# Queries of tiles 1 to 8 in whole score buffers, and the first attention tile scored between thirds of the last two gate products

## The diff under test

1. The queries of tiles 1 to 8 go into a score buffer each (both halves, 768 columns) instead of the two projection banks, and are signalled once. ScalarE copies a tile whole; the copy of the transposed queries of the tile before stands between two counts.
2. A gate product becomes three steps, one per third. Up to three counts follow each gate product, instead of two or three.
3. The four items of tile 0 are scored in the two transposing banks between thirds of gate products 6 and 7 (the last two), the A items by a product of 128 keys for all heads at once, with their divisions among them. Their probabilities go to buffers in `work`. The product of the sample's own keys (`EXTRA`) moves there as well.
4. The gate of tile 0 is loaded in two parts, the first behind gate product 6 and the last count.

The core of the diff:

```diff
-    return [("QK", i, j) for j in range(2 * chunks_of(i) if ITEMS[i][1] == "A" else 1)]
+    return [("QK", i, j) for j in range(2 * chunks_of(i) if ITEMS[i][1] == "A" and ITEMS[i][0] else 1)]
...
-    for i in range(1, len(ITEMS)):
+    at = [[] for _ in range(last[len(ITEMS) - 1] + 1)]
+    for i in range(FIRST_ITEMS, len(ITEMS)):
         units, before = score_steps(i), buffer_of(i)[1]
-        if before is None and first[i] < 2:
-            early += units
-            continue
         low = 0 if before is None else last[before] + 1
...
-    steps, waiting, mixes = [("DIVIDE", 0)] + early + [("EXTRA",)], [], []
+    steps, waiting, mixes = [], [], []
     for b, groups in enumerate(plan):
         steps += out[b] + masks[b] + [("ADD",) + s[1:] for s in out[b]]
         steps += scores[b]
         for i, g in groups:
-            if ITEMS[i][0] == 0 and g == 0 and i:
-                steps.append(("DIVIDE", i))
             steps.append(("PT", i, g))
...
-    return at % 2, same[at - 2] if at >= 2 else None
+    return at % 2, same[at - 2] if at >= 2 and (ITEMS[i][1] != "A" or at >= 4) else None
...
-        steps += [("QUERIES", t, 0)] + [("QUERIES", t, 1)] * (t < SMP) + [("QUERIES_T", t - 1)] + [("COUNT",)] * 2
+        steps += [("QUERIES", t, half) for half in range(halves(t))] + [("COUNT",), ("QUERIES_T", t - 1), ("COUNT",)]
     for f in range(KD):
-        if f == KD - 1:
-            steps += [("QK", 0, 0)]
-        steps.append(("GATE", f))
+        between = {KD - 2: [[("QK", 0, 0)], [("QK", 1, 0), ("DIVIDE", 0)], [("QK", 2, 0), ("DIVIDE", 1)]],
+                   KD - 1: [[("QK", 3, 0), ("DIVIDE", 2)], [("DIVIDE", 3), ("EXTRA",)], []]}.get(f, [[]] * 3)
+        for c in range(3):
+            steps += [("GATE", f, c)] + between[c]
         if f == 0:
             steps.append(("QUERIES_T", SMP))
-        steps += [("COUNT",)] * min(3 if f in (0, 3) else 2, SEARCH_STEPS - steps.count(("COUNT",)))
+        steps += [("COUNT",)] * min(3, SEARCH_STEPS - steps.count(("COUNT",)))
     assert steps.count(("COUNT",)) == SEARCH_STEPS
...
-        if s[0] in ("MEM", "INDEX", "GATE", "QK", "OUT", "EXTRA"):
+        first_qk = s[0] == "QK" and s[1] < FIRST_ITEMS
+        if s[0] in ("MEM", "INDEX", "QK", "OUT") and not first_qk:
             score[s] = u
             u += 1
-        if s[0] in ("KEYS", "QUERIES"):
+        if s[0] == "GATE" and s[2] == 0:
+            score[s[:2]] = u
+            u += 1
+        if s[0] == "KEYS" or s[0] == "QUERIES" and s[1] == 0:
             proj[s] = v
             v += 1
-        for q in range({"NORM": 2, "CACHE": 1, "MEM_T": 1, "KEYS_T": 2, "QUERIES_T": 2, "PT": 1
+        elif s[0] == "QUERIES" and s[2] == 0:
+            score[s[:2]] = u
+            u += 1
+        for q in range({"NORM": 2, "CACHE": 1, "MEM_T": 1, "KEYS_T": 2, "QUERIES_T": 2, "PT": 1, "EXTRA": 2, "QK": 2 * first_qk
                         }.get(s[0], 0)):
...
+FIRST_ITEMS = 4
...
+        first_prob_a = [work[:, 6720 + 512 * b:7232 + 512 * b] for b in range(2)]
...
-                    projected(sp, "QUERIES", SMP)
+                    scores_made(sp, ("QUERIES", SMP))
...
+                        if f == KD - 2:
+                            gates_stored(KD // 2)
+                            sp.wait_ge(act_counted, SEARCH_STEPS)
+                            gate_load(0, slice(0, 4))
 
                     def tile_load(t):
                         if t < 2:
-
-                            for b in range(2):
-                                sp.wait_ge(gate_stored[b], 16 * sum(gate_stores(f) for f in range(b, KD, 2)))
+                            gates_stored(KD)
                         else:
                             sp.wait_ge(x_stored[t % 2], 16 * (t // 2))
                             sp.wait_ge(mixed_a, t - 1)
+                        if t == 0:
+                            gate_load(0, slice(4, KD))
                         for tile, rows in x_parts(t, layer):
                             sp.dma_start(tile, rows).then_inc(x_loaded[t % 2], 16)
-                        sp.dma_start(gate_sb[t % 2][:, :, 0:ROWS[t]],
-                                     gate_dram[:, :, t * P:t * P + ROWS[t]].rearrange("f p n -> p f n")
-                                     ).then_inc(gate_loaded[t % 2], 16)
+                        if t:
+                            gate_load(t, slice(0, KD))
...
+                            if step in PROJ_USE:
+                                out, full = projection_bank(step), proj_full
+                            elif half == 0:
+                                out, full = score_buffer(step[:2])[:, 0:512], score_full
+                            else:
+                                out, full = score_ps[SCORE_USE[step[:2]] % 2][:, 512:1024], score_full
...
+                                last = project(out[0:r, :], 512, lhs, w0)
+                                if step in PROJ_USE:
+                                    last.then_inc(full, 1)
...
+                            f, c = step[1:]
+                            if f == c == 0:
                                 pe.wait_ge(gate_w0_loaded, 16)
-                            else:
+                            elif c == 0:
                                 for b in range(1 if f < 4 else 2):
                                     pe.wait_ge(w_loaded[b], 16 * (3 if layer and b == 0 else 2))
                             if f < 2:
-                                for half in range(halves(SMP - 1)):
-                                    projection_taken(pe, "QUERIES", SMP - 1, half)
-                                projection_taken(pe, "QUERIES", SMP, 0)
-                            score_buffer(step)
+                                queries_taken(pe, 0)
+                            if c == 0:
+                                score_buffer(step[:2])
 
 
                             at = P * (f % 4)
-                            w = w_slot[f // 4][:, :, at:at + P] if f else gate_w0
-                            for c, o in enumerate(gate_banks(f)):
-                                for k in range(KD):
-                                    last = nc.tensor.matmul(o, w[:, k, :], hT_v[:, k, THIRD * c:THIRD * (c + 1)],
-                                                            start=(k == 0), stop=(k == KD - 1))
-                            last.then_inc(score_full, 1)
...
+                        elif kind == "QK" and step[1] < FIRST_ITEMS:
+
+                            i = step[1]
+                            what, g = ITEMS[i][1:]
+                            banks = first_banks(step)
+                            for q in range(2):
+                                turn_taken(pe, ("QUERIES_T", SMP) if i == 0 else ("QK", i - 1, 0), q)
+                            for pair in range(2):
+                                for u in range(2):
+                                    rows = slice(HD * u, HD * (u + 1))
+                                    w = N_MEM if what == "M" else P
+                                    k = (akT[rows, 0:P] if what == "A" else bkT[rows, 0:P] if what == "B" else
+                                         mkT[rows, 0, pair, :])
+                                    q = (aqT[rows, 2 * g + pair, 0:P] if what == "A" else
+                                         (bqT if what == "B" else mqT)[rows, pair, 0:P])
+                                    last = nc.tensor.matmul(banks[u][:, w * pair:w * (pair + 1)], q, k,
+                                                            start=True, stop=True)
+                                    if pair == 1:
+                                        last.then_inc(turn_full, 1)
...
+                                for f in (KD - 2, KD - 1):
+                                    scores_taken(pe, ("GATE", f))
...
-                            ps, free = projection(step)
-                            if t >= 2:
-                                turn_made(act, ("QUERIES_T", t - 2), 1)
-                            elif t == 0:
+                            if t == 0:
+                                ps, free = projection(step)
                                 act.wait_ge(rope_done, TILES)
-
-                            src = ([ps[DEC * j:DEC * (j + 1), 0:256] for j in range(3)] if t == SMP else
-                                   [ps[0:r, 256 * j:256 * (j + 1)] for j in range(2)])
-                            if half == 0:
+                                src = [ps[:, 0:256], ps[:, 256:512]] if half == 0 else [None, None, ps[:, 0:256]]
+                            elif half == halves(t) - 1:
+                                ps, free = scores(step[:2])
+                                if t >= 2:
+                                    turn_made(act, ("QUERIES_T", t - 2), 1)
+                                src = ([ps[DEC * j:DEC * (j + 1), 0:256] for j in range(3)] if t == SMP else
+                                       [ps[:, 256 * j:256 * (j + 1)] for j in range(3)])
+                            else:
```

(123 more changed lines are left out.)

23 lines of the change are left out of this document (8 added, 15 removed).

## The computation

```python
h = rms_norm(xp, g_norm[l])
a_q, a_k, a_v, i_q, i_k, i_w, b_q, b_k, b_v, m_q, gate = project(h, w_in[l], pos_p)
# A: 8 heads, 64 wide, over the top 256 keys of the indexer's score (chunk-causal)
score = einsum('bqh,bqhl->bql', iw, relu(einsum('bqhd,bld->bqhl', iq, ik_all))) * IDX_SCALE
_, idx = lax.top_k(score, topk)
o_a = dsa_prompt(a_q, i_q, i_w, a_k, a_v, i_k)      # softmax over the picked keys
o_b = swa_prompt(b_q, b_k, b_v, sink[l])            # 4 heads, window of chunks c-2..c, sinks
o_m = memory_attend(m_q, mk, mv)                    # 4 heads, 256 memory tokens
y = concatenate([o_a, o_b, o_m], -1) * silu(gate)   # 1024 wide
xp = xp + einsum('btm,md->btd', y, w_out[l])
# the same for the 32 sample frames against their caches
```

## Where the time went without the edit

| | before |
|---|---|
| median of 3 runs | 1515.72 us (1515.17 to 1523.28) |
| the profiled execution: own time / span | 1516.38 us / 1514.6 us |
| TensorE matmul (PE) busy | 1366.2 us, 90% |
| VectorE (DVE) busy | 950.9 us, 63% |
| ScalarE (ACT) busy | 663.8 us, 44% |
| GpSimd (POOL) busy | 153.2 us, 10% |
| counts on ScalarE, L1139 | 198.0 us busy, x192 |
| counts on VectorE, L1429 | 226.0 us busy, x256 |
| gate products, L981 | 135.2 us busy, x448 |
| mean granted TensorE clock | 0.965 |

### One profiled run, no edit

The page is one execution under the profiler, slowest core; times in us unless marked ns, Lnnn a source line. Parts: engine busy times, 40 slices in busy tenths (PEclk is TensorE's granted clock), DMA queues, the critical chain, the costliest instruction groups (busy, mean ns, idle before and its releaser), DMA issues. The chain is left out here.

```text
span 1514.6 us, 19828 instructions
## 1 busy us (share of the span) xinstructions
PE 1366.2 (90%) x6364; PEld 772.9 (51%) x6364; DVE 950.9 (63%) x2699; ACT 663.8 (44%) x1667; POOL 153.2 (10%) x190
## 2 busy tenths in 40 slices
PE   7999999799879899998899999988996998999981
PEld 3545555466545445554555545555664444555450
DVE  3456568867645677876235564887775556777743
ACT  2234356655543344444113344666554433445332
POOL 1010123300000000000001011331000000000003
PEclk9999999899979999999899999998997999999996
DMA  7103300313131211113331150002314111111106
GB/s 219 48 26 99 115 21 1 111 44 84 62 99 56 77 36 57 57 50 119 107 120 37 33 182 29 0 27 100 77 65 126 56 56 56 57 56 56 36 5 260
DMA packets 90650, 110.70 MB, mean 73 GB/s; under 512 B 24032, under 2 KB 62656, under 8 KB 90560
## 3 DMA queue, kind: packets, MB, share of 16 engines
q1 hardware_dynamic: 90560, 109.54, 23.0%
HBM read 83.86 MB, written 25.76 MB: 72 GB/s over the span
## 5 line engine op out<-in xcount | busy, mean ns | idle before, releaser
L893 PE MATMUL score_ps<-w_slot,work 128*128 128x512 f32 x512 | 229.9, 603 | 14.8 <-issue 14.8
L1139 ACT ACTIVATE work<-bias,neg_trial 128x768 bf16<-128x768 f32 (+2 forms) x192 | 198.0, 1035 | 91.0 <-DVE neg_trial L1425 91.0
L1429 DVE TENSOR_SCALAR_CACHE_REDUCE work<-bias,trial 128x384 f32<-128x384 f32 (+3 forms) x256 | 226.0, 883 | 6.9
L893 PE MATMUL out_bm_ps<-w_slot,hT 128*128 128x512 f32 (+1 forms) x480 | 201.0, 572 | 4.9 <-ACT work L1242 4.9
L1297 ACT COPY work<-turn_ps 128x512 f32<-128x512 f32 (+1 forms) x102 | 57.9, 575 | 265.9 <-PE turn_ps L878 265.2
L893 PEld LDWEIGHTS score_ps<-w_slot,work 128*128 128x128 f32 x512 | 95.9, 192 | 135.4 <-issue 135.2
L893 PE MATMUL out_a_ps<-w_slot,hT 128*128 128x256 f32 (+2 forms) x480 | 155.6, 477 | 0.0
L893 PEld LDWEIGHTS out_bm_ps<-w_slot,hT 128*128 128x128 f32 x480 | 88.9, 190 | 100.7 <-issue 100.3
L981 PE MATMUL score_ps<-hT,w_slot 128*128 128x352 f32 x448 | 135.2, 460 | 1.4 <-ACT gate_raw L1261 1.4
L1277 ACT ACTIVATE hT<-hT,neg_top 128x128 f32<-128x128 f32 (+8 forms) x144 | 116.5, 811 | 16.6 <-DVE neg_top L1556 16.5
L1331 POOL TENSOR_TENSOR work<-work,norm_sb 128x512 f32<-128x512 f32 (+1 forms) x32 | 37.4, 1170 | 843.6 <-DMA norm_sb<-norm_scratch 843.6
(11 more groups left out here) (193 smaller groups left out, 1869.0 us busy)
## 6 DMA issues: line engine op xcount, KB each, us to landing
w_slot<-in_w_in_dram SPq DMA_DIRECT2D x8, 2048.0 KB, 9.1
work<-gate_scratch SPq DMA_DIRECT2D x16, 512.0 KB, 5.0
x_scratch<-gate_raw SPq DMA_DIRECT2D x16, 512.0 KB, 3.5
gate_raw<-in_x_prompt_dram SPq DMA_DIRECT2D x14, 512.0 KB, 3.7
norm_sb<-norm_scratch SPq DMA_DIRECT2D x56, 128.0 KB, 2.9
gate_raw<-x_scratch SPq DMA_DIRECT2D x14, 512.0 KB, 3.5
gate_scratch<-gate_raw SPq DMA_DIRECT2D x16, 264.0 KB, 3.2
gate_scratch<-gate_raw SPq DMA_DIRECT2D x8, 528.0 KB, 2.7
```

The costliest lines, as they stand in the source:

```text
L893: last = nc.tensor.matmul(out[:, 0:cols], lhs(k), w[:, k, 0:cols], start=(k == 0), stop=(k == KD - 1))
L1139: ins = nc.scalar.activation(signs[c][0:r, 0:NKEYS[t]], bias[0:r, KEY_OFF[t]:KEY_OFF[t + 1]], ACT.Sign, bias=neg_trial[0:r, i:i + 1], accu ...
L1429: linked(nc.vector.tensor_scalar(tie_a[0:ROWS[t], 0:NKEYS[t]], scored(c), value[0:ROWS[t], c:c + 1], None, ALU.is_ge, ALU.add, accum_out=c ...
```

## Expected

TensorE was taken to set the pace, the chain of counts close behind. The early gate gain was not to last; 15 us per layer behind the gate stage, twice, gave 1515.7 - 30 = 1485.7, taken as 1486 us, range 1468 to 1502.

## On the chip

The kernel now needs 3.7% less time.

The changed kernel takes 1464.82 us (median of 4 runs, 1460.24 to 1466.3) against 1517.9 us for the kernel before on the same chips (4 runs, 1515.17 to 1523.28): a ratio of 0.963, 95% interval 0.961 to 0.966, 53 us less. The profiled span fell from 1514.6 to 1458.5 us.

What follows compares the result with a forecast made beforehand.

Steps and rivals of the forecast that it cites:

- 15 us per layer: First output product of each layer: at about 428 us instead of 443.71, 15 us less; two layers give 30 us.
- The queries' stall goes: Ahead of the first gate product: with queries in score buffers it starts at about 282.5 us, about 10 us earlier.
- I do not expect that gain to last: Gate product 6: TensorE waits some 8 us for VectorE, so the gate stage ends near 408 us, as before.
- count 20: ScalarE's chain of counts: this one about 6 us sooner than 323.85; twelve more, 5.23 us apart, end at 380.7 us.
- First output product some 18 to 20 us behind the gate stage: Behind the gate stage: 34.8 us shrink to 18 to 20, as the gate still goes through memory; about 428 us.
- Later attention gives or takes little: Attention after the first output product: keeps TensorE busy and should neither add nor return much.
- The way to the other side: Gate products 6 and 7: three counts each and item waits cost 15 to 20 us per layer; about 1525 us; slower 0.04.

## Looking back

### Why the direction was right and the time too high

The measured cause, first: two separate gains per layer both reach the first output product. With the queries alone in score buffers the kernel took 1494.03 us (25.6 us less; in layer 0's timeline the first output product came 14.6 us sooner); with the first tile alone scored between the gate thirds it took 1491.97 us (27.6 us less, 14.7 us in the timeline). Their sum, 53.2 us, is the measured 53.1. The profiles of the two parts alone agree with this less closely: over both layers their leads at the first output product are 24.9 and 25.0 us, together 5 us less than the 55.0 of the whole change, for a reason that is not shown. The forecast was 1486 us with a range of 1468 to 1502; 1464.82 lies below it.

The forecast allowed 15 us per layer, and layer 0 gave 27.8. Its first output product was to come at about 428 us and came at 415.9, 12.1 us sooner. Of these, 4.4 us lie at the end of the gate stage (put near 408, measured 403.6) and 7.7 behind it (put at up to 20 us, measured 12.3). So two steps failed, and the second is the larger.

- **The queries' stall goes: right.** The forecast had gate product 0 about 10 us sooner. It came 12.2 us sooner in the profiled executions, of which 1.7 us were there before the queries. The 7.64 us of waiting went, and 12.40 us for two thirds of the product became 9.63.
- **"I do not expect that gain to last": the step that failed at the gate stage.** The forecast said that TensorE would wait some 8 us for VectorE inside gate product 6 and end the gate stage near 408 us, as before. The wait is there, but it is 5.13 us, and the stage ended at 403.6. VectorE had been expected free at about 386 us; its last count ended at 377.9. The forecast also took an unchanged end of the gate stage to mean that the early start was lost; yet the scores of the first tile are done by then, so a part of what the queries had gained was spent on work that had merely moved. With the queries alone, all 14.6 us were still there at the first output product.
- **Why the counts came sooner.** The forecast put count 20 on ScalarE at 317.9 us, 6 us sooner than before, and the last of the 32 counts 62.8 us behind it. The 62.8 us were right (from 310.67 to 373.46); count 20 came 13.2 us sooner. Of these, 1.3 us stood there at the first count, 5.7 us were won while the queries were made, and 6.1 us ahead of count 17, which waited behind the SiLU of gate product 0 (308.57 us before, 295.39 after). The forecast had no term for the 5.7: before, a pair of counts took 12.05 us per tile of queries, after, 10.98, the pace at which TensorE makes a tile of queries. The traces show a reason, though no run takes it away alone. Before, GpSimd's rotation of the queries ran from 277.39 us beside VectorE's short operations between two counts, and three of them took 0.65 to 0.77 us instead of 0.17. They ended at 278.15, 278.83 and 280.19 us, each 0.02 to 0.03 us behind an instruction of GpSimd (278.12, 278.81, 280.17). After, the rotation runs mostly beside the long count operations, and one short operation per tile is slowed (0.68 us at 254.54). The Trainium skill, "SBUF — State Buffer", section "Who interferes with whom", says that a VectorE instruction with two SBUF inputs contends with a GpSimd instruction that reads SBUF. The trace agrees for these four operations, which all have two such inputs (margin from count and quota, for one); one with a single input, `neg_trial`, also took 0.65 us beside the rotation of the sample's queries, at 283.68 us. With the queries put back into the projection banks and the rest of the change kept, three operations per tile were slow again and the last count ended at 389.9 us. With the counts put back in their old order but the score buffers kept, the pair stayed at 10.97 us and the kernel at 1464.26 us: the buffers did it, not the order of the counts. The three counts behind each gate product were not tested alone. With the queries alone changed and two or three counts there, the last count began on ScalarE at 384.49 us instead of 373.46, so the lists differ by 11.0 us at that point.
- **"First output product some 18 to 20 us behind the gate stage": the term that was mis-sized.** It came 12.3 us behind it, from 34.8. The reason given, that the gate must go out to memory and back, is not on the path: with the gate of tile 0 loaded in one piece behind the input rows the distance was 12.3 us again and the ratio 0.966 against 0.963. Of the 22.5 us that went, 12.0 were idle time of TensorE for scores and divisions (0.20, 0.88, 5.50, 2.17, 2.81 and 1.12 us, 12.7 in all, of which 0.7 is left). About 3.7 us were scores that now stand in the gate stage. The rest, an estimate of 6.5 us, is the clock: the same remaining instructions kept TensorE busy for some 18.2 us of the 21.9 before, at a mean granted clock of 0.75, and for 11.7 after, at 1.00. The forecast named the idle time and the slow transposes but then let a memory trip replace a good part of them.
- **Later attention gives or takes little: right.** The leads of 27.8 and 55.0 us at the first output products of the two layers end as 56.1 in the spans.
- **The way to the other side** (items and counts hold gate products 6 and 7 by 15 to 20 us) happened at a smaller size: from the start of gate product 6 to the end of the stage it is 39.8 us instead of 30.2. That is 9.6 us, of which 5.13 are the wait and the rest moved scores and a slower clock. With every item one third later the wait fell to 0.53 us and the kernel to 1453.08 us. So the counts' chain does cost time on the path in the changed kernel, 6.4 us per layer by the timeline.

### What to carry to other kernels

When a change starts a stage sooner and moves work into it, compare the point at which both versions have done the same work, here the first output product, and not the end of the stage. Before a trip through memory is put in the place of an idle time, set its issue and its landing against the work that runs beside it. An item that needs another engine belongs behind the point at which that engine's own chain ends: one third of a gate product, 5 us of TensorE work, was the difference between waiting 5.13 and 0.53 us.

### What was not expected of the hardware

- The same short operations of VectorE, 7 elements in each partition, take 0.17 us alone and 0.65 to 0.77 us beside GpSimd's rotation, where each ends 0.02 to 0.03 us behind the instruction of GpSimd that was under way. Three slowed operations per tile cost 1.6 us and one costs 0.5; the difference is that between 12.05 and 10.98 us for a pair of counts.
- Behind the wait of 5.13 us TensorE ran at a granted clock of 0.50: the eight scoring matmuls took 2.08 us where they take 1.14 behind a wait of 0.53, and the next gate third 5.68 instead of 5.00.
